# Input rows, router constants and gate weights of an RWKV layer requested at later points of the program

## The chip, the core and the metric

The kernel runs on one core of a Trainium2 chip. The metric is the device time of one execution in microseconds; lower is better. The core has five instruction streams that run side by side and meet through semaphores: TensorE (PE), VectorE (DVE), ScalarE (ACT), GpSimd (POOL) and SyncE (SP). Transfers between the device memory and the on-chip memory run on DMA engines; SP and POOL ask for nearly all of them here.

## The reference, cut to what matters

One inference step of a decoder of two layers. The tokens are 16 learned ones, 256 of a prompt and 8 x 8 of sampled sequences, 336 in all, each 1024 wide. The first layer is an RWKV-7 time mixing, a recurrence over a 64 x 64 state in each of 16 heads, followed by a mixture of 16 experts; the second is a differential attention followed by experts again.

```python
def _rwkv7_step(S, inp):
    r, w, k, v, a, b = inp
    sa = jnp.einsum('bhij,bhj->bhi', S, a)
    S = S * w[:, :, None, :] + sa[..., None] * b[:, :, None, :] + v[..., None] * k[:, :, None, :]
    return S, jnp.einsum('bhij,bhj->bhi', S, r)
...
    r = xr @ w_rkv[0]
    k = xk @ w_rkv[1]
    v = xv @ w_rkv[2]
    g = jax.nn.sigmoid(xg @ gw1) @ gw2
...
    out = (o.astype(x.dtype) * g) @ w_out
...
            x = _layernorm(DEEPNORM_ALPHA * x + h, post_ln[l, 0, 0], post_ln[l, 0, 1])
            x = _layernorm(DEEPNORM_ALPHA * x + _moe(x, router_w, router_b, moe_w_gate[l], moe_w_up[l], moe_w_down[l]),
                           post_ln[l, 1, 0], post_ln[l, 1, 1])
```

Three inputs of this matter here: the rows of x (needed once more for the residual `ALPHA * x + h`), the gate weights `gw2` (1024 columns on 128 rows) and the router's weights and constants.

## The kernel before, in words

Each engine's program is written out in full, in a fixed order; no scheduler moves anything. The parts around the change, with their times in the profile:

- The projections r, k and v (until about 139 us): 24 blocks of matmuls, counted by the semaphore `rkv_mm`. VectorE mixes neighbouring tokens from `xT`, the transposed input; `mix_ready` 48 says that the last mix is done. The tile `YT` lies in the same memory as `xT`, so rows of x can be loaded into `YT` only from then on.
- `sample_past` (line 916, from 140 us): 128 matmuls of 64 x 16 against the sampled sequences' states, which the trace shows as 256 records, since an f32 matmul is run in two passes. Their results are copied by ScalarE into `QS`.
- The recurrence in five chunks (from 149 us to 316 us): `front(k)` (line 929) transposes operands (line 944) and forms the products L, G and H, then come the levels of a triangular inverse, beside which pieces of the chunk before are run (`beside`, line 1053). `gh_mm` counts G and H, `o_mm` the outcomes; `o_mm` reaches `NCH` = 5 at the last outcome (`outcome`, line 1006).
- ScalarE copies the new states of the sampled sequences into two buffers `OUTS` (`wkvs_ready`), and POOL stores them, two stores for each of four pairs.
- Gates, group norm and the output projection (from 300 us). The gate products wait for `in_lora2` 48, the third load on that semaphore, which is `gw2` (line 1093). `z_ready` 8 says that the eight blocks going into the projection are done; SP's first loads of expert weights and POOL's load of gains wait for it.
- Router preparation on VectorE waits for `in_mconst` (line 2576) and the first residual for `in_rest` 80 (line 2448), the five loads of rows of x.

POOL's program is a line of waits and DMA requests: an entry whose wait isn't met holds all that follow. Its helper `ld` (line 652) issues a load and counts it on a semaphore.

Of the kernel before, what the change touches and what calls it, by code (L numbers as in the profile page):

```python
# [17 lines left out]
P = 128  # L18
D = 1024
NC = D // P  # L20
N_META, SEQ = 16, 256
TP = N_META + SEQ
SB, SS = 8, 8
TS = SB * SS
# [5 lines left out]
NCH = len(ORDER)  # L30
# [20 lines left out]
TAIL = TP - 2 * P  # L51
# [42 lines left out]
def after(stage, n):  # L94

    return n + (SHARED[stage][1] if stage in SHARED else 0)
# [50 lines left out]
def build(nc, I, O, const, at):  # L147
    ctx = ExitStack()
    with ctx:
        sems = {}  # L150

        def S(name):
            name = SHARED.get(name, (name, 0))[0]
            if name not in sems:
                sems[name] = ctx.enter_context(nc.semaphore(name))
            return sems[name]
# [9 lines left out]
        def cut(n, where=None):  # L166
            if where is not None:
                return A[:, where:where + n]
            v = A[:, top[0]:top[0] + n]
            top[0] += n  # L170
            assert top[0] <= ARENA, top
            return v
# [31 lines left out]
        YT = cut(3 * D)  # L204
        xT = chan(YT[:, 0:NC * T])
        YT = YT.rearrange("p (t n) -> p t n", t=3)
# [31 lines left out]
        gw2 = cut(1024)  # L238
# [199 lines left out]
        xp_rows = I["x_prompt"][0]  # L438
        xs_rows = I["x_sample"].rearrange("b s d -> (b s) d")
# [18 lines left out]
        def over(stage, n, k):  # L458

            for who, stages in OVER.items():  # L460
                at_ = 1
                for name, adds in stages:
                    if name == stage:
                        return S("o_" + who), sum(a for _, a in stages) * n + at_ + k
                    at_ += adds

        def overflow(eng, l, who, block, before, after_all, start=None):

            adds = sum(a for _, a in OVER[who])

            def skip(k, n):
                eng.wait_ge(S("o_" + who), adds * n + 1)
                eng.sem_inc(S("o_" + who), adds * k)

            more = NBLK - 1
            most = eng.value_load(cnt_i[0:1, E_:E_ + 1], min_val=0, max_val=T)
            with eng.If(most > SLOTS):
                before()
                with eng.Fori(0, E_) as i:
                    cnt = eng.value_load(cnt_i[0:1, bass.ds(i, 1)], min_val=0, max_val=T)  # L480
                    if start:
                        start(i)
                        eng.drain()
                    with eng.Fori(1, NBLK) as b:
                        n = NOV * l + more * i + b - 1
                        with eng.If(cnt + (CAP - SLOTS) > b * CAP):
                            block(i, b, n)
                        with eng.Else():
                            skip(1, n)
                after_all()  # L490
            with eng.Else():
                skip(NOV, NOV * l)
# [158 lines left out]
        def _(pool):  # L651
            def ld(dst, src, name):
                pool.dma_start(dst, src).then_inc(S(name), 16)
# [22 lines left out]
            for bp in range(4):  # L676
                for e in range(2):
                    ld(NAT[bp][64 * e:64 * e + 64, :].rearrange("p (h j) -> p h j", h=H),
                       sw[2 * bp + e, 0].rearrange("h i j -> i h j"), f"in_nat{bp}")
            pool.wait_ge(S("rkv_mm"), 24)  # L680
            ld(gw2, I["rwkv_g_w2"][0], "in_lora2")
            pool.wait_ge(S("mix_ready"), after("mix_ready", 48))
            ld(YT[0:N_META, 0, :], I["meta_tokens"], "in_rest")
            ld(YT[N_META:P, 0, :], xp_rows[0:P - N_META, :], "in_rest")
            ld(YT[:, 1, :], xp_rows[P - N_META:2 * P - N_META, :], "in_rest")
            ld(YT[0:TAIL, 2, :], xp_rows[2 * P - N_META:SEQ, :], "in_rest")
            ld(YT[TAIL:TAIL + TS, 2, :], xs_rows, "in_rest")

            for bp in range(4):
                pool.wait_ge(S("wkvs_ready"), after("wkvs_ready", 2 * (bp + 1)))  # L690
                for e in range(2):
                    pool.dma_start(O["new_wkv_sample"][2 * bp + e, 0].rearrange("h i j -> i h j"),
                                   OUTS[bp % 2][64 * e:64 * e + 64, :].rearrange("p (h j) -> p h j", h=H)
                                   ).then_inc(S(f"out_wkvs{bp % 2}"), 16)
            pool.wait_ge(S("gh_mm"), 2 * NCH)
            ld(gconst, cd[:, heads0:heads0 + 512], "in_rows")
            ld(mconst, cd[:, mconst0:mconst0 + nM], "in_mconst")
            ld(rw, I["router_w"].rearrange("(c p) n -> p c n", p=P), "in_mconst")
            ld(rbB, I["router_b"].unsqueeze(0).to_broadcast([P, E_]), "in_mconst")
# [2193 lines left out]
```

## Time and profile before

| | |
|---|---|
| median of 3 runs | 1121.48 us (1120.56 to 1124.5) |
| profiled execution | 1121.08 us |
| its span in the profile | 1119.4 us |
| TensorE busy | 1026.7 us (92%), 10373 matmuls, 10374 weight loads |
| VectorE busy | 533.0 us (48%) |
| ScalarE busy | 365.4 us (33%) |
| GpSimd busy | 66.6 us (6%) |
| mean granted clock of TensorE | 0.976 of full |

All times of rows are microseconds from the start of the span, which ends 1.7 us short of the execution's own time. A program's matmul shows as one or more matmul records (PE) and weight loads (PEld). In a timeline, rows of one kind are merged with their count; in brackets stands how long the engine was idle before and which instruction released it. In the chain of waits, "issue" is time in which the engine waited for nothing that the profile shows. The DMA share is the mean busy share of the core's 16 DMA engines.

### The profile page before, as it was taken

What the parts mean: (1) busy time and instruction counts of PE and PEld (TensorE: products, weight loads), DVE (VectorE), ACT (ScalarE), POOL (GpSimd) and SP (SyncE); (2) the same over time, 40 slices, a digit from 0 to 9 for tenths busy, and PEclk for the clock granted to TensorE, in tenths of its full rate; (3) what the DMA queues carried; (4) which work ended last, traced back from release to release, by engine and by line L of the source; (5) the groups of instructions that cost most, each with busy time, mean ns of one, the idle gap of its engine ahead of it and who ended that gap; (6) DMA issues with size and microseconds to landing.
All of it is one profiled execution on the core that took longest, in us unless ns stands there. A gap on an engine that the chain in (4) does not pass through costs nothing.

```text
span 1119.4 us, 23937 instructions
## 1 busy us (share of the span) xinstructions
PE 1026.7 (92%) x10373; PEld 709.1 (63%) x10374; DVE 533.0 (48%) x1055; ACT 365.4 (33%) x736; POOL 66.6 (6%) x101
## 2 busy tenths in 40 slices
PE   5999868899999999999998799989979999999994
PEld 4988868788867644544443799867657554444542
DVE  6866556656676921212123844485545712121215
ACT  3446434444442611111101634464334311111112
POOL 3002000011000000000000112012000000000000
PEclk9999979999999999999999899999979999999997
DMA  9713020013112999999999704356754499999992
GB/s 319 254 33 76 1 71 4 3 42 116 57 40 105 418 422 422 423 423 421 422 422 391 281 1 154 143 207 231 276 173 196 189 424 422 422 424 422 423 409 84
DMA packets 58110, 273.31 MB, mean 244 GB/s; under 512 B 5185, under 2 KB 7754, under 8 KB 33938
## 3 DMA queue, kind: packets, MB, share of 16 engines
q1 hardware_dynamic: 48112, 237.45, 52.8%
q0 software_dynamic: 9264, 33.97, 9.5%
q8 instruction: 85, 1.39, 0.5%
q10 hardware_dynamic: 626, 0.32, 0.1%
q14 instruction: 23, 0.19, 0.1%
HBM read 265.29 MB, written 6.46 MB: 243 GB/s over the span
## 4 chain that ended last, share of the span: by engine, by line
PE 76%; DVE 11%; DMA 6%; ACT 3%; issue 2%; DVEq 2%; ACTq 0%
PE ps L800 70%; DMA arena<-in_moe_w_up 3%; DMA arena<-in_moe_w_gate 3%; PE ps L944 1%; PE ps L1523 1%; ACT arena L1651 1%; DVE arena L2144 1%; DVE xtm_lo L2566 1%; DVE arena L2452 1%; PE ps L1223 1%; DMA arena<-in_const 1%; PE ps L1343 1%; ACT arena L1654 1%; DVE arena L2252 0%; DVE arena L2282 0%
## 5 line engine op out<-in xcount | busy, mean ns | idle before, releaser
L800 PE MATMUL ps<-arena 64*64 64x64 f32 (+12 forms) x7444 | 583.1, 319 | 33.2 <-issue 8.1
L800 PEld LDWEIGHTS ps<-arena 64*64 64x64 f32 (+5 forms) x7444 | 316.9, 137 | 271.5 <-issue 208.3
L1654 ACT COPY arena<-ps 128x512 f32<-128x512 f32 (+7 forms) x306 | 125.2, 430 | 300.0 <-PE ps L800 158.5
L2538 DVE TENSOR_TENSOR arena<-arena,ps 128x512 f32<-128x512 f32 x16 | 17.4, 1086 | 164.5 <-PE ps L800 164.5
L2549 DVE SCALAR_TENSOR_TENSOR yy_lo<-ps,arena,yy_hi 128x512 fp32r<-128x512 f32 x32 | 22.7, 747 | 123.0 <-ACT yy_hi L1651 123.0
L1651 ACT ACTIVATE arena<-ps,arena 128x256 f32<-128x256 f32 (+4 forms) x98 | 45.9, 504 | 108.2 <-PE ps L800 81.0
L1651 ACT ACTIVATE pw_hi<-arena 128x1024 fp32r<-128x1024 f32 x40 | 42.3, 1058 | 89.4 <-PE ps L800 89.4
L800 PE MATMUL ps<-px_hi,pw_hi 128*128 128x336 f32 x192 | 62.7, 327 | 3.0 <-DVE px_lo L2370 1.7
L800 PE MATMUL ps<-px_lo,pw_hi 128*128 128x336 f32 x192 | 61.0, 317 | 0.0
L800 PE MATMUL ps<-px_hi,pw_lo 128*128 128x336 f32 x192 | 60.8, 317 | 0.0
L1651 ACT ACTIVATE arena<-arena 128x1 f32<-128x1 f32 (+8 forms) x79 | 48.8, 650 | 19.5 <-DVE arena L2441 16.3
L1651 ACT ACTIVATE yy_hi<-ps,arena 128x512 fp32r<-128x512 f32 x32 | 20.5, 684 | 106.3 <-PE ps L800 106.3
L2359 DVE TENSOR_TENSOR pw_lo<-arena,pw_hi 128x1024 fp32r<-128x1024 f32 x24 | 29.4, 1225 | 42.8 <-ACT pw_hi L1651 42.7
L800 PE MATMUL ps<-yy_hi,sg 128*128 128x512 f32 (+1 forms) x96 | 40.4, 421 | 5.0 <-DVE arena L2525 2.7
L2523 DVE TENSOR_TENSOR arena<-arena,ps 128x512 f32<-128x512 f32 (+1 forms) x48 | 32.5, 684 | 23.1 <-PE ps L800 23.1
L800 PE MATMUL ps<-pw_hi,px_hi 128*128 128x512 f32 (+1 forms) x96 | 40.6, 423 | 3.0 <-DVE px_lo L2370 3.0
L800 PE MATMUL ps<-rx_hi_hi,pwr_hi 128*128 128x336 f32 x96 | 33.0, 344 | 10.6 <-ACT rx_hi_hi L1651 5.0
L2150 DVE TENSOR_TENSOR pwr_lo<-arena,pwr_hi 128x1024 fp32r<-128x1024 f32 x24 | 29.4, 1224 | 26.9 <-ACT pwr_hi L1651 26.6
L1651 ACT ACTIVATE arena<-ps 128x512 f32<-128x512 f32 (+2 forms) x19 | 10.9, 574 | 92.8 <-PE ps L800 92.8
L800 PE MATMUL ps<-pw_hi,px_lo 128*128 128x512 f32 (+1 forms) x96 | 39.1, 407 | 0.0
L800 PEld LDWEIGHTS ps<-px_hi,pw_hi 128*128 128x128 f32 x192 | 36.2, 189 | 4.5 <-issue 2.4
L800 PE MATMUL ps<-pw_lo,px_hi 128*128 128x512 f32 (+1 forms) x96 | 38.9, 406 | 0.0
(245 smaller groups left out, 1375.3 us busy)
## 6 DMA issues: line engine op xcount, KB each, us to landing
arena<-in_moe_w_gate SPq DMA_DIRECT2D x64, 1024.0 KB, 16.5
arena<-in_moe_w_up SPq DMA_DIRECT2D x64, 1024.0 KB, 19.4
arena<-in_moe_w_down SPq DMA_DIRECT2D x64, 1024.0 KB, 18.7
arena<-in_rwkv_w_rkv SPq DMA_DIRECT2D x5, 2048.0 KB, 20.8
arena<-in_w_kv_shared SPq DMA_DIRECT2D x4, 2048.0 KB, 20.2
arena<-in_cache_k POOLq DMA_DIRECT2D x16, 512.0 KB, 4.9
arena<-in_cache_v POOLq DMA_DIRECT2D x16, 512.0 KB, 5.6
arena<-in_rwkv_w_out SPq DMA_DIRECT2D x2, 2048.0 KB, 10.4
```

Source lines behind the costliest of these rows:

```text
L800: return pe.matmul(out, lhsT, rhs, start=start, stop=stop)
L944: m = pe.transpose(ps[:, b + hf, P * c:P * c + P], src[:, 4 * hf + c, o0:o0 + P], ident)
L1223: m = pe.transpose(ps[0:n, 4 + g % 4, P * c:P * c + P], X[:, 4 * hf + c, t0:t0 + n], ident)
L1343: m = pe.transpose(ps[:, 2, P * f:P * f + P], HH[:, P * f:P * f + P], ident)
L1523: m = pe.transpose(ps[:, 2 * g + hf, P * c:P * c + P], PGK[b % 4][:, g, P * (4 * hf + c):P * (4 * hf + c) + P], ident)
L1651: return act.activation(out, in_, func, **k)
L1654: return act.copy(out, in_)
L2150: tt(lo, w_in(L_RKV + n // 4)[:, :, P * (n % 4):P * (n % 4) + P], hi.bitcast(F32), ALU.subtract).then_inc(S("rw_lo"), 1)
L2359: tt(lo, w_in(L_KV + co // 4)[:, :, P * (co % 4):P * (co % 4) + P], hi.bitcast(F32), ALU.subtract).then_inc(S("pw_lo"), 1)
L2523: tt(YT[0:n, t, h], YT[0:n, t, h], ps[0:n, 6 + i % 2, :], ALU.add).then_inc(S("add_done"), 1)
L2538: tt(HH.rearrange("p (k q) -> p q k", k=NF), HS.rearrange("p (q k) -> p q k", k=NF), bank(3).rearrange("p (q k) -> p q k", k=NF), ALU.mult ...
L2549: stt(YY[ROWS[j]][1][:, h], bank(4 + hf), gsl, YY[ROWS[j]][0][:, h].bitcast(F32), ALU.mult, ALU.subtract).then_inc(S("yl_ready"), 1)
```

## The change

In POOL's program the load of `gw2` moves from behind the loads of the states to between the first and the second pair of stores of states. The five loads of rows of x move behind the load of `gconst`, with a wait for the last outcome (`o_mm` at `NCH`) in place of that for `mix_ready`. The router's constants, weights and bias stay behind them, and so come after that wait too. Two waits go.

```diff
-            pool.wait_ge(S("rkv_mm"), 24)
-            ld(gw2, I["rwkv_g_w2"][0], "in_lora2")
-            pool.wait_ge(S("mix_ready"), after("mix_ready", 48))
-            ld(YT[0:N_META, 0, :], I["meta_tokens"], "in_rest")
-            ld(YT[N_META:P, 0, :], xp_rows[0:P - N_META, :], "in_rest")
-            ld(YT[:, 1, :], xp_rows[P - N_META:2 * P - N_META, :], "in_rest")
-            ld(YT[0:TAIL, 2, :], xp_rows[2 * P - N_META:SEQ, :], "in_rest")
-            ld(YT[TAIL:TAIL + TS, 2, :], xs_rows, "in_rest")
-
             for bp in range(4):
                 pool.wait_ge(S("wkvs_ready"), after("wkvs_ready", 2 * (bp + 1)))
                 for e in range(2):
                     pool.dma_start(O["new_wkv_sample"][2 * bp + e, 0].rearrange("h i j -> i h j"),
                                    OUTS[bp % 2][64 * e:64 * e + 64, :].rearrange("p (h j) -> p h j", h=H)
                                    ).then_inc(S(f"out_wkvs{bp % 2}"), 16)
+                if bp == 0:
+                    ld(gw2, I["rwkv_g_w2"][0], "in_lora2")
             pool.wait_ge(S("gh_mm"), 2 * NCH)
             ld(gconst, cd[:, heads0:heads0 + 512], "in_rows")
+            pool.wait_ge(S("o_mm"), NCH)
+            ld(YT[0:N_META, 0, :], I["meta_tokens"], "in_rest")
...
+            ld(YT[TAIL:TAIL + TS, 2, :], xs_rows, "in_rest")
             ld(mconst, cd[:, mconst0:mconst0 + nM], "in_mconst")
             ld(rw, I["router_w"].rearrange("(c p) n -> p c n", p=P), "in_mconst")
             ld(rbB, I["router_b"].unsqueeze(0).to_broadcast([P, E_]), "in_mconst")
```

POOL's program before, from the last load of a state to the first three stores; `in_rwkv_g_w` of 128x1024 is `gw2`, and the waits named `stage_...` are stages of a shared semaphore:

```order
21 L653 DMA arena<-in_rwkv_g_w 128x1024 [waits rkv_mm]
22 L653 DMA arena<-in_meta_tokens 16x1024 [waits stage_dve]
23 L653 DMA arena<-in_x_prompt 112x1024
24 L653 DMA arena<-in_x_prompt 128x1024
25 L653 DMA arena<-in_x_prompt 16x1024
26 L653 DMA arena<-in_x_sample 64x1024
27 L692 DMA out_new_wkv_sample<-arena 64x16x64 [waits stage_act]
28 L692 DMA out_new_wkv_sample<-arena 64x16x64
29 L692 DMA out_new_wkv_sample<-arena 64x16x64 [waits stage_act]
```

The same place in the changed kernel, up to the second pair of stores:

```order
21 L683 DMA out_new_wkv_sample<-arena 64x16x64 [waits stage_act]
22 L683 DMA out_new_wkv_sample<-arena 64x16x64
23 L653 DMA arena<-in_rwkv_g_w 128x1024
24 L683 DMA out_new_wkv_sample<-arena 64x16x64 [waits stage_act]
25 L683 DMA out_new_wkv_sample<-arena 64x16x64
```

The six loads are gone from the start of the recurrence, and `gw2` now stands between two pairs of stores without a wait of its own. The end of the recurrence on POOL in the changed kernel, where before the row of `in_const` 128x512 (`gconst`) was followed at once by that of 128x275 (`mconst`):

```order
30 L653 DMA arena<-in_const 128x512 [waits gh_mm]
31 L653 DMA arena<-in_meta_tokens 16x1024 [waits o_mm]
32 L653 DMA arena<-in_x_prompt 112x1024
33 L653 DMA arena<-in_x_prompt 128x1024
34 L653 DMA arena<-in_x_prompt 16x1024
35 L653 DMA arena<-in_x_sample 64x1024
36 L653 DMA arena<-in_const 128x275
37 L653 DMA arena<-in_router_w 128x8x16
38 L653 DMA arena<-in_router_b 128x16
```

The five loads of rows stand ahead of the three of the router, and all eight behind a wait for the last outcome. No other engine's instructions move.

## Rows read from the trace of the kernel before

**Rows 1.** Page, part 3: the instruction queue's packets, MB and share.
```profile
q8 instruction: 85, 1.39, 0.5%
```

**Rows 2.** Chain of waits, 120 to 400 us: start us, us, what.
```profile
140.27 3.33 PE ps L800 x213
...
143.60 4.90 issue
...
149.95 3.60 PE ps L944 x16
...
285.52 1.90 PE ps L944 x16
...
295.88 0.98 issue
```

**Rows 3.** Timeline of GpSimd: start us, us, engine, line, operation [idle before].
```profile
138.88 0.76 POOL L653 DMA_DIRECT2D arena<-in_rwkv_g_w  x1 [35.48 <-PE ps L800]
...
229.32 1.71 POOL L692 DMA_DIRECT2D out_new_wkv_sample<-arena  x2 [87.09 <-ACT arena L1654]
...
233.21 1.82 POOL L692 DMA_DIRECT2D out_new_wkv_sample<-arena  x2 [2.17 <-ACT arena L1654]
```

**Rows 4.** Stretches of 0.5 us: length, PE busy (matmuls), granted clock, DMA share, GB/s.
```profile
145.00:145.50 0.50, 0.00 (x0) 0.62 1.01 401
...
147.00:147.50 0.50, 0.00 (x0) 0.50 0.25 57
...
155.00:155.50 0.50, 0.50 (x28) 0.64 0.00 0
...
165.50:166.00 0.50, 0.00 (x0) 0.60 0.00 0
```

**Rows 5.** Same, 228 to 239 us: PE, PEld, DVE, ACT, POOL, clock, DMA, GB/s.
```profile
235.00:235.50 0.50, 0.50 (x25) 0.36 (x26) 0.00 (x0) 0.48 (x2) 0.03 (x1) 1.00 0.98 180
```

**Rows 6.** Instruction queue in 0.1 us from 145.9, 234.0, 238.1, 294.5, 297.9, 335.3.
```profile
q8 instruction: 1, 0.02, 79.6%
...
q8 instruction: 1, 0.02, 88.4%
...
q8 instruction: 1, 0.02, 68.9%
...
q8 instruction: 1, 0.02, 60.0%
...
q8 instruction: 1, 0.02, 54.8%
...
q8 instruction: 1, 0.02, 57.4%
```

**Rows 7.** Timeline of all engines, 132 to 156 and 284 to 375 us.
```profile
145.11 0.76 DVE L2258 COPY arena<-arena 128x512 f32<-128x512 f32 x2
...
148.49 1.46 PE L800 MATMUL ps<-arena 64*64 64x16 f32 x43 [4.90 <-issue]
...
155.54 0.59 ACT L1654 COPY arena<-ps 128x512 f32<-128x512 f32 x1 [1.37 <-PE ps L800]
...
288.58 0.58 ACT L1654 COPY arena<-ps 128x512 f32<-128x512 f32 x1 [0.27 <-PE ps L800]
```

**Rows 8.** Stretches of 5 us: length, PE busy (matmuls), granted clock, DMA share, GB/s.
```profile
115.00:120.00 5.00, 2.37 (x16) 1.00 0.00 0
...
315.00:320.00 5.00, 5.00 (x52) 1.00 0.00 0
```

**Rows 9.** Timeline: readers of the moved tiles, and the copy of the last outcome.
```profile
305.48 1.00 ACT L1654 COPY arena<-ps 128x336 f32<-128x336 f32 x2 [0.67 <-PE ps L800]
...
315.35 0.27 ACT L1654 COPY arena<-ps 128x128 f32<-128x128 f32 x1 [1.94 <-PE ps L800]
...
359.54 0.28 DVE L2580 TENSOR_TENSOR arena<-arena 128x128 f32<-128x128 f32 x1
...
363.85 0.69 DVE L2452 SCALAR_TENSOR_TENSOR arena<-arena,ps 128x512 f32<-128x512 f32 x1 [2.76 <-PE ps L800]
```

More of the change, by code:

```diff
@@ L694, in _ @@
                                    ).then_inc(S(f"out_wkvs{bp % 2}"), 16)
+                if bp == 0:
+                    ld(gw2, I["rwkv_g_w2"][0], "in_lora2")
             pool.wait_ge(S("gh_mm"), 2 * NCH)
             ld(gconst, cd[:, heads0:heads0 + 512], "in_rows")
+            pool.wait_ge(S("o_mm"), NCH)
+            ld(YT[0:N_META, 0, :], I["meta_tokens"], "in_rest")
+            ld(YT[N_META:P, 0, :], xp_rows[0:P - N_META, :], "in_rest")
+            ld(YT[:, 1, :], xp_rows[P - N_META:2 * P - N_META, :], "in_rest")
+            ld(YT[0:TAIL, 2, :], xp_rows[2 * P - N_META:SEQ, :], "in_rest")
+            ld(YT[TAIL:TAIL + TS, 2, :], xs_rows, "in_rest")
             ld(mconst, cd[:, mconst0:mconst0 + nM], "in_mconst")
```

## The prediction

> **What bounds the kernel now.** I read the page first: TensorE is busy 92% of the span (table above), so whatever stops it moves the end, and the instruction queue carries 85 packets and 1.39 MB [rows 1]. The chain of waits comes next. Around 140 us it runs through TensorE alone: 213 matmul records, then 4.90 us of "issue" (a wait for nothing that the profile shows), then the last 43 records of the same group [rows 2, 7]. Nothing on VectorE or ScalarE is waited for there, so the question is what the "issue" is.
>
> The timeline of GpSimd shows the five x loads and the gate weights issued from 138.88 us on [rows 3]. Their sizes are 512 KB for the weights and 64, 448, 512, 64 and 256 KB for the rows, 1.86 MB in all. The view by stretches shows when their traffic ends, near 147.5 us: the DMA share is 1.01 at 145.0 and 0.25 at 147.0 [rows 4]. The instruction queue has a single packet in the whole stall, at 145.9 us, and TensorE starts again at 148.49, 2.6 us later [rows 6, 7].
>
> My reading: TensorE runs out of instructions, and the refill stands behind the loads. The page gives 10,373 matmuls and 10,374 weight loads on 85 packets, so about 122 matmuls with their weight loads per packet. A second restart calibrates an undisturbed refill: "issue" of 0.98 us from 295.88 ends at 296.86 [rows 2], and the next packet is at 297.9 [rows 6], 1.0 us on. I take that as the time from request to packet. From the packet at 294.5 to the restart at 296.86 it is 2.4 us. So a refill takes 3.4 us where nothing is in its way.
>
> That second "issue" was itself no late refill: the packet at 294.5 minus 1.0 puts the request at 293.5, and from there to 295.88 the block of 122 matmuls was used up in 2.4 us, one less than a refill takes. So I book nothing for the router constants that leave this place, although their loads are issued just before it.
>
> The second price is the clock. In the stall the granted clock falls from its full level (2.4 GHz) to half (1.2 GHz): 0.62 in the half microsecond from 145.0, and on its way back at 0.64 in that from 155.0 [rows 4]. TensorE works 7 us at half level after it restarts.
>
> **What the change does, part by part.**
>
> *Loads leave 139 to 142 us: the stall shrinks.* The records before the stall run at 3.33 us / 213 = 15.6 ns. 122 of them take 1.9 us, so the refill was asked for at 143.60 - 1.9 = 141.7. Undisturbed it would be used at 141.7 + 3.4 = 145.1. TensorE would then stand 1.5 us, not 4.9: gain 3.4 us. Bounds: 0, if the packet was late for another reason; 4.9, if the wait goes altogether.
>
> *The clock stays up.* Three pieces of work ran at half level. The last 43 matmuls of the group: 1.46 us [rows 7] against 43 x 15.6 ns = 0.7, so 0.8. The 16 transposes of L944: 3.60 us against 1.90 at full level [rows 2], so 1.7. The 64 matmul records up to the copy of LM: from 153.56 to 155.54 is 2.0 us; at full level from 287.42 to 288.58 is 1.2 us [rows 2, 7], so 0.8. Sum 3.3 us. Does a stall of 1.5 us leave the clock alone? Between 115 and 120 us TensorE is busy 2.37 of 5 us and the clock stays 1.00 [rows 8], so I take the whole 3.3. Bounds: 0 (it falls all the same) and 3.3 + 1.7 (a second fall, at 165.5 [rows 4], comes just before the transposes of the next step, and could go when its timing shifts; they would save the 1.7 again). What is late next: VectorE's two copies end at 145.87 [rows 7]; it then waits for TensorE's L matmuls, which come near 149. So it doesn't take the gain back.
>
> *Gate weights between the first stores of states.* GpSimd issues the first two stores at 229.32 for 1.71 us and is idle until 233.21 [rows 3]; one issue of 0.76 us fits, nobody behind it is later. The data is another matter: 512 KB at about 400 GB/s is 1.3 us, from about 232.5, beside the end of the first stores. A refill packet is at 234.0, the next at 238.1 [rows 6]. The second was asked for at 237.1, when TensorE began a new block; the first was usable at 234.0 + 2.5 = 236.5, so there is 0.6 us to spare. I take 0.9 us of delay, which costs 0.3. Bounds: 0; and 3.3 us of delay, as the packet at 145.9 had (142.7 expected), which costs 2.7 us and the clock's 3.3. The reader of the weights is the gate product whose copy is at 305.48 [rows 9], 70 us on: hidden, and if that cover went, it would cost the landing time, 4.5 us.
>
> *Rows of x at the last outcome.* The last outcome ends at 315.35, where ScalarE copies it [rows 9]. Eight issues follow (five rows, router constants, weights, bias) at 0.5 to 0.9 us each, about 5 us; the data is over by about 323. TensorE has 52 matmuls in 315 to 320 and no DMA beside it [rows 8]; after the outcome its next refill packet is at 335.3 [rows 6], so none falls into the traffic. The router weights are read at 359.54, the rows at 363.85 [rows 9]: 36 us of cover. At nothing. Without the cover the rows would cost about 8 us, issue and landing. The loads of the expert weights wait for z_ready, which comes after the whole of the output projection's gates, when the new traffic is gone. The wait added to GpSimd has behind it only these loads, the gains (which wait for z_ready anyway) and the prompt's states. Bounds: 0, and 1 us if ScalarE's or VectorE's own refill there is late.
>
> **Sum.** 3.4 + 3.3 - 0.3 = 6.4 us. The profiled execution took 1121.08 us with a span of 1119.4; it would be 1114.7. The median of the timed runs is 0.4 us above it, so 1115.1 us. All that follows 150 us starts by counts, not by time of day: expert loads wait for z_ready and the matmuls, so the gain should pass through the two stages in which the DMA is the limit.
>
> **A rule that speaks against this.** The trace has 1.39 MB / 85 = 16.4 KB per packet [rows 1]. The Trainium skill, page "Runtime: NRT & Kernel Launch", section "Instruction fetch mechanics", says that an engine's instructions are refilled in 16 KiB blocks over a DMA queue of the sequencer's own while the current block runs, and that crossing a block is mostly hidden. The size agrees with the trace. By its second half a refill with a free queue costs nothing and the stall would go from 4.9 to 0. The 0.98 us at 295.88 with a packet that was not late speaks for the smaller gain. As a mechanism of this kernel I carry it below as the third rival.
>
> **Rivals.**
> 1. *The clock falls all the same.* For it: 0.8 us of idleness ahead of the group and 1.5 us in its midst stand close together, and the second fall came in idleness too [rows 4]. Against it: 2.6 us of idleness near 117 did not bring one [rows 8]. Time: gain 3.4 - 0.3 = 3.1, so 1118.4 us.
> 2. *The stall isn't the loads'.* The packet could be late by its own queue or by TensorE's order of requests. For it: no row shows when a request is made. Against it: the packet falls just in the tail of the traffic, and others come 1.0 us after a restart. Time: as before, 1121.5 us.
> 3. *The whole stall goes*, because the refill is early enough once the queue is free: 4.9 + 3.3 - 0.3 = 7.9, so 1113.6; and 1111.9 if the second fall of the clock goes as well.
> 4. *Slower: the refill at 234 stands behind the gate weights and both pairs of stores.* The stores move some 180 GB/s with the engines full [rows 5], 1.05 MB in 5.9 us, and the weights 1.3 us more: 7.2 us late, 6.6 us of stall after the 0.6 to spare, 3.3 for the clock, 9.9 in all, less the 6.7 gained: 1124.7 us. It decides from a delay of 4.0 us on. Against it: in the kernel before, the packet passed beside the same stores [rows 6], and 1.86 MB of backlog cost the packet at 145.9 only 3.3 us.
>
> **How the numbers follow.** Forecast 1115.1, chance 0.50, its own range 1113.6 to 1116.8 (the refill shorter or longer by half a microsecond, the cost at 234 between 0 and 1, a microsecond for the clock). Rival 1 0.20, rival 2 0.14, rival 3 0.12, rival 4 0.04. The range of 8 in 10 is 1112 to 1121: it takes in rivals 1 and 3 and the lower edge of rival 2. What a measurement of this kernel can tell from no change is 0.3%, 3.4 us, so the border is 1118.1. Faster: 0.50 + 0.12 + somewhat under half of rival 1 (0.09) = 0.71. Same: the rest of rival 1 and rival 2, 0.25. Slower: 0.04.
>
> **What would show it.** Right: in the stretch 139 to 150 us no software traffic, the instruction packet near 142.7, "issue" of about 1.5 us after some 213 records, clock 1.00 through 155, L944 at 1.9 us; the transposes of L944 after the gate weights' landing at most 0.3 us later than the shift; VectorE's first use of the rows at the same distance from z_ready as before. Wrong: an "issue" of 4 us or more with an idle DMA (rival 2); half clock after a short stall (rival 1); a new "issue" of over a microsecond near 230 (rival 4).

## The result: the time after, and the profile after

| | before | after |
|---|---|---|
| median | 1122.39 us (1120.56 to 1124.5, 9 runs) | 1119.49 us (1117.17 to 1122.0, 9 runs) |
| ratio, 95% interval | | 0.9972, 0.9960 to 0.9984 |
| profiled execution, span | 1121.08, 1119.4 | 1122.0, 1120.2 |

The changed kernel is 2.9 us faster, less than half of the 6.4 us that were forecast, and by less than the 0.3% (3.4 us) that the prediction set as the border of "faster". A second series with the changed kernel gave 1119.63 us (12 runs) and a ratio of 0.998 (0.9968 to 0.9992). The profiled execution is the longest of its nine (1122.0 us), so stages are compared here, not spans. Two corrections to the text ahead of the prediction: the recurrence has six steps, not five, the sampled sequences' one and five of the prompt, and `NCH` is 6. And the trace shows two records for each of the 128 matmuls of `sample_past`, not why there are two. No term of the sum hangs on either.

The chain of waits of the changed kernel answers [rows 2]: start us, us, what.

```profile
142.44 3.33 PE ps L799 x213
145.77 1.05 issue
146.82 0.87 PE ps L799 x43
147.69 1.90 PE ps L943 x16
...
163.28 3.31 PE ps L943 x16
...
228.14 1.90 PE ps L943 x16
...
293.33 0.98 issue
```

The "issue" inside the group of 64x16 matmuls is 1.05 us instead of 4.90, the last 43 records run at full level (0.87), and so do the 16 transposes (1.90). In this profile the forecast holds up to here (the stall even shorter than the 1.5 us expected); only the transposes of the next step are still at 3.31. The 0.98 us at 293.33 stands where 295.88 stood, as long as before.

The timeline of GpSimd (start us, us, engine, line, operation, idle before) answers [rows 3] and shows that the change does what it says.

```profile
224.13 1.66 POOL L683 DMA_DIRECT2D out_new_wkv_sample<-arena  x2 [120.14 <-ACT arena L1653]
225.78 0.57 POOL L653 DMA_DIRECT2D arena<-in_rwkv_g_w  x1
228.03 1.85 POOL L683 DMA_DIRECT2D out_new_wkv_sample<-arena  x2 [1.67 <-ACT arena L1653]
...
313.32 0.53 POOL L653 DMA_DIRECT2D arena<-in_meta_tokens  x1 [23.56 <-PE ps L799]
```

The stretches (length, PE, PEld, DVE, ACT and POOL busy with counts, granted clock, DMA share, GB/s) answer [rows 4] and [rows 8].

```profile
146.00:146.50 0.50, 0.00 (x0) 0.00 (x0) 0.50 (x2) 0.00 (x0) 0.00 (x0) 1.00 0.00 0
155.00:155.50 0.50, 0.50 (x50) 0.50 (x44) 0.42 (x2) 0.08 (x1) 0.00 (x0) 1.00 0.00 0
165.50:166.00 0.50, 0.50 (x4) 0.50 (x3) 0.00 (x0) 0.37 (x1) 0.00 (x0) 0.50 0.00 0
115.00:120.00 5.00, 2.54 (x17) 2.27 (x15) 4.85 (x10) 1.67 (x3) 0.00 (x0) 1.00 0.00 0
120.00:125.00 5.00, 4.83 (x22) 4.86 (x23) 3.46 (x11) 0.00 (x0) 0.00 (x0) 0.67 0.00 2
315.00:320.00 5.00, 4.60 (x37) 2.38 (x35) 3.09 (x5) 2.94 (x8) 2.93 (x5) 1.00 1.00 282
```

No traffic is left beside the stall (DMA share 0.00 at 146.0). New is the half level (1.2 GHz) after 120 us: 22 matmuls in the five microseconds where the profile of the kernel before has 37:

```profile
120.00:125.00 5.00, 5.00 (x37) 4.98 (x36) 2.93 (x9) 1.46 (x4) 0.00 (x0) 1.00 0.00 2
```

So far this is one profile against one.

### The profile page after: what moved, and what is told of

Read it like the earlier page. It is cut to its first block, busy times and chain, and to the rows that moved or that the text cites. A ratio compares the mean times of both kernels' runs of the same rounds, so it can differ in the third digit from the quotient of the medians.

```text
span 1120.2 us, 23937 instructions
## 1 busy us (share of the span) xinstructions
PE 1030.7 (92%) x10373; PEld 707.8 (63%) x10374; DVE 533.1 (48%) x1055; ACT 365.7 (33%) x736; POOL 66.6 (6%) x101
## 3 DMA queue, kind: packets, MB, share of 16 engines
q1 hardware_dynamic: 48112, 237.45, 52.9%
q8 instruction: 85, 1.39, 0.5%
## 4 chain that ended last, share of the span: by engine, by line
PE 77%; DVE 10%; DMA 6%; ACT 3%; issue 2%; DVEq 2%; ACTq 0%
PE ps L799 71%; DMA arena<-in_moe_w_up 5%; PE ps L1522 1%; PE ps L943 1%; ACT arena L1650 1%; DVE xtm_lo L2565 1%; DMA arena<-in_const 1%; DVE arena L2451 1%; PE ps L1222 1%; ACT arena L1653 1%; PE ps L1342 1%; DVE arena L2143 0%; DVE arena L2282 0%; DVE arena L2281 0%; DVE arena L2251 0%
## 5 line engine op out<-in xcount | busy, mean ns | idle before, releaser
L799 PEld LDWEIGHTS ps<-arena 64*64 64x64 f32 (+5 forms) x7444 | 313.7, 137 | 274.1 <-issue 218.4
L2548 DVE SCALAR_TENSOR_TENSOR yy_lo<-ps,arena,yy_hi 128x512 fp32r<-128x512 f32 x32 | 22.7, 747 | 123.0 <-ACT yy_hi L1650 123.0
L2522 DVE TENSOR_TENSOR arena<-arena,ps 128x512 f32<-128x512 f32 (+1 forms) x48 | 32.5, 684 | 22.8 <-PE ps L799 22.8
## 6 DMA issues: line engine op xcount, KB each, us to landing
arena<-in_moe_w_up SPq DMA_DIRECT2D x64, 1024.0 KB, 19.6
```

The source lines that it names most:

```text
L799: return pe.matmul(out, lhsT, rhs, start=start, stop=stop)
L2522: tt(YT[0:n, t, h], YT[0:n, t, h], ps[0:n, 6 + i % 2, :], ALU.add).then_inc(S("add_done"), 1)
L2548: stt(YY[ROWS[j]][1][:, h], bank(4 + hf), gsl, YY[ROWS[j]][0][:, h].bitcast(F32), ALU.mult, ALU.subtract).then_inc(S("yl_ready"), 1)
```

## The stages over many profiles

Both kernels were profiled again, the kernel before six times in all and the changed one four times, and every experiment once; the same milestones were read from each timeline. "Start" is from the fourth 128x336 matmul, near 19.6 us, to the group of 64x16 (the expectations below call it the first), "stall" the "issue" within the group, "A" from the group's start to the second step's transposes, "B" from there to the fourth step's, "C" from there to the sixth and last step's, "D" from there to VectorE's first residual. The last column says when the clock fell to half in or after the group: before its stall began, during it, or after TensorE had restarted.

| profile | start | stall | A | B | C | D | clock falls |
|---|---|---|---|---|---|---|---|
| before | 120.7 | 4.9 | 27.8 | 65.2 | 52.2 | 78.4 | during |
| before_a | 120.7 | 3.3 | 26.2 | 66.2 | 52.8 | 79.0 | before |
| before_b | 120.7 | 2.8 | 25.9 | 65.1 | 53.8 | 77.4 | before |
| before_c | 122.2 | 3.7 | 26.4 | 65.8 | 52.6 | 79.0 | before |
| before_d | 122.2 | 2.9 | 26.0 | 65.6 | 52.3 | 78.2 | before |
| before_e | 120.7 | 2.8 | 25.9 | 66.2 | 53.6 | 79.2 | before |
| after | 122.5 | 1.1 | 20.8 | 64.8 | 54.8 | 78.7 | not |
| after_again | 122.2 | 0.2 | 23.0 | 65.3 | 52.8 | 78.7 | before |
| after_c | 122.3 | 0.7 | 23.3 | 65.4 | 53.7 | 78.7 | before |
| after_d | 122.2 | 0.8 | 22.3 | 66.1 | 53.0 | 78.2 | after |
| x_only | 120.7 | 1.3 | 22.8 | 65.5 | 51.7 | 78.5 | after |
| gw_only | 120.7 | 1.3 | 24.3 | 64.9 | 55.2 | 78.8 | after |
| x139 | 122.2 | 3.8 | 26.4 | 64.4 | 53.5 | 78.7 | during |
| gw_late | 122.1 | 1.0 | 22.4 | 65.6 | 52.9 | 78.4 | after |
| spin | 122.2 | 0.4 | 23.1 | 63.5 | 52.5 | 79.1 | before |
| spin2 | 123.0 | 1.5 | 22.8 | 63.4 | 52.9 | 77.3 | after |
| spin3 | 120.7 | 1.3 | 23.9 | 62.8 | 52.9 | 77.5 | during |
| spin4 | 120.6 | 1.2 | 22.6 | 62.8 | 51.8 | 78.6 | after |

Means of the six profiles of the kernel before and the four of the changed one: stall 3.4 to 0.7 (gain 2.7), A 26.4 to 22.4 (gain 4.0), start 121.2 to 122.3 (loss 1.1), C 52.9 to 53.6 (loss 0.7); B gains 0.2, D nothing. Together 2.4 us at the first residual.

That these 2.4 us lie near the 2.9 us of the timed runs proves little, as the table ends at a third of the span. From the first residual to the end it is 755.8 us in the mean before (755.3 to 756.9) and 757.3 after (756.3 to 758.6), so 1.4 us of the gain are gone again in these profiles. The larger part goes behind 725 us, where the clock is longer at half level: these are the stretches in the profile before, then in the one after.

```profile
720.00:740.00 20.00, 15.72 (x103) 12.77 (x101) 13.23 (x54) 10.28 (x51) 6.91 (x13) 0.91 0.67 258
```

```profile
720.00:740.00 20.00, 16.13 (x98) 13.09 (x97) 14.01 (x54) 10.94 (x54) 6.93 (x13) 0.83 0.77 284
```

The mean clock of 0.83 stands in all four profiles of the changed kernel, in gw_only, in x139 and in one of six of the kernel before; in all others it is 0.91 or 1.00. Whether it belongs to the change isn't shown.

## Experiments

In each diff the base is the changed kernel unless it says otherwise. Ratios are to the kernel before, run in the same series.

**The two parts alone.** x_only moves only the rows of x, with the router's constants behind them:

```diff
+            pool.wait_ge(S("rkv_mm"), 24)
+            ld(gw2, I["rwkv_g_w2"][0], "in_lora2")
             for bp in range(4):
...
-                if bp == 0:
-                    ld(gw2, I["rwkv_g_w2"][0], "in_lora2")
```

> Only the five loads of rows of x (and with them the router's three) move to the last outcome; the gate weights stay at about 139 us. Theory A (refills: the changed kernel's gain was reached near 150 us and partly lost again between 228 and 283 us, where the gate weights stand among the stores): 512 KB stay ahead of the refill at 141.7, so its packet comes at 142.7 to 143.5 and the stall there is 1.0 to 2.5 us; no issue of 0.6 us near 237; 1 to 2 us faster than the changed kernel, so 4 to 5 us below the kernel before (ratio 0.9955 to 0.9965). Theory B (clock: the full 6.4 us was gained, and falls of the clock at other idle places took the rest): the refills between 228 and 283 us change nothing, ratio as the changed kernel's, 0.997.

gw_only leaves the rows of x at their first place and moves the gate weights:

```diff
+            pool.wait_ge(S("mix_ready"), after("mix_ready", 48))
+            ld(YT[0:N_META, 0, :], I["meta_tokens"], "in_rest")
...
             pool.wait_ge(S("gh_mm"), 2 * NCH)
             ld(gconst, cd[:, heads0:heads0 + 512], "in_rows")
-            pool.wait_ge(S("o_mm"), NCH)
...
```

> Only the gate weights move to behind the first pair of stores; the rows of x stay at about 139 us. 1.34 MB stay ahead of the refill. Theory A: the stall at about 143.6 stays at 3.5 to 4.5 us and the clock still falls, the issue near 237 appears: ratio 0.999 to 1.001. Theory B: the same stall, ratio 0.999. If the stall is under 2 us although 1.34 MB stand ahead of it, the size of the backlog isn't what delays the refill, and the order of the queues is.

Measured: x_only 1120.66 us, ratio 0.9982 (0.9969 to 0.9995); gw_only 1120.49 us, 0.9975 (0.9963 to 0.9987). Theory A of x_only (0.9955 to 0.9965) missed: without the gate weights among the stores it isn't faster than the changed kernel, which had 0.998 in the same series. gw_only isn't what its expectation says. With the gate weights their wait for `rkv_mm` 24 had gone, and that wait had held the rows too. `mix_ready` 48 is met far earlier, so the rows were asked for at 103.7 us, right behind the states (timeline of GpSimd, gw_only):

```profile
97.15 6.54 POOL L653 DMA_DIRECT2D arena<-in_state_wkv  x8 [42.63 <-PE ps L799]
103.68 0.53 POOL L653 DMA_DIRECT2D arena<-in_meta_tokens  x1
104.20 1.76 POOL L653 DMA_DIRECT2D arena<-in_x_prompt  x3
105.95 0.51 POOL L653 DMA_DIRECT2D arena<-in_x_sample  x1
```

So it had no traffic at 140 us either, and its stall of 1.3 us fits. x139 puts the wait back, for what gw_only was meant to be (base gw_only):

```diff
+            pool.wait_ge(S("rkv_mm"), 24)
             pool.wait_ge(S("mix_ready"), after("mix_ready", 48))
             ld(YT[0:N_META, 0, :], I["meta_tokens"], "in_rest")
...
```

> The rows of x issued near 139 us, behind the wait for the last projection block as in the kernel before, the gate weights among the stores. 1.34 MB ahead of the refill, between the 0.5 MB with which the packet came 2.4 us after the group's first matmul and the 1.86 MB with which it came 5.6 us after it. If the delay follows the backlog, the packet is at 4.3 to 4.8 us and the stall 3 to 4 us; if only the gate weights ahead of the rows delay it, it is at 2.4 and the stall 1.3.

Measured (one profiled execution, 1124.88 us): a stall of 3.8 us with 1.34 MB of rows ahead. The rows were asked for at 140.60 us instead of 103.68, with the same gate weights behind them:

```profile
140.60 0.74 POOL L653 DMA_DIRECT2D arena<-in_meta_tokens  x1 [37.04 <-PE ps L800]
```

The stall therefore goes with the backlog: the packet of the instruction queue comes 1.8 to 2.0 us after the group's start with none (144.4 for a group from 142.44), 2.4 with the 0.5 MB of x_only, 4.3 in x139, and 4.2 to 5.6 with the 1.86 MB of the kernel before. TensorE restarts 2.2 to 2.8 us after the packet in all of them. That the long stall is the loads' is shown; that it grows in proportion to their size is not, as 1.34 MB brought 3.8 us and 1.86 MB 2.8 to 4.9.

**The changed kernel and the kernel before, again.**

> The changed kernel once more, to see which parts of its profile repeat. Theory A: the issue of 1.05 us after 213 records, 0.6 us after the gate weights' load and the larger issues between 263 and 277 us repeat to within 0.2 us. Theory B: the falls of the clock near 120, 162 and 192 us repeat; if they do not, they are chance and belong to both kernels. Ratio 0.997 in any case.

> The kernel before once more, for its profile alone. If the loads delay the refill by their place in the queues, the stall after 213 records repeats at 4.5 to 5.3 us, with the refill's packet 5.3 to 6.0 us after the group's first matmul (5.6 in the first profile). If that profile was a chance, the stall is under 2 us here. The clock: if its falls are chance, one near 118 us is as likely here as in the changed kernel.

> The kernel before a third time, same expectation. The stretch from the group's first matmul to the first residual took 223.6 us in the first profile and 219.2 and 219.8 in two profiles of the changed kernel; if these are the kernels' own, this and the other repeat lie within 1.5 us of 223.6.

> The kernel before a fourth time: stall 2.8 to 4.9 us, refill's packet 4.2 to 5.6 us after the group's first matmul, half clock from 145 us. Three profiles of it show no fall near 120 us; if one comes here, that fall is chance, and no part of the change.

> The changed kernel a third time, for its profile. Theory D (the clock falls somewhere in the sparse first stage in nearly every execution, so removing the stall does not remove a fall): the clock falls between 143 and 148 us although the stall is under 1.4 us, and from the group's first matmul to the second chunk's transposes it takes 22 to 23.5 us. Theory E (the fall goes with the stall, the two profiles differ by chance): no fall there, 20.8 us. Near 120 us: if the fall there belongs to this kernel, it is here again and the group starts 122 us after the first matmul; if it is chance, 120.7 is as likely.

> The changed kernel a fourth time, same expectation as the third. The stall after the group's first part is 0.2 to 1.4 us by every theory; the gate weights among the stores make the two chunks that follow take 52.8 to 54.8 us against 52.2 to 53.8 in three profiles of the kernel before.

> The kernel before, once more. If the fall of the clock near 120 us belongs to the changed kernel's kind: none here, 120.7 us from the first 128x336 matmul to the group. If it is chance: it may come, then 122.2. In both, a stall of 2.8 to 4.9 us in the group of 64x16 and the half clock behind it; 1122.4.

> The kernel before, a further time: the same two cases as for before_d. With both it is the sixth profile of this kernel; two falls would make three of six and chance the likelier, none would make one of six against seven of seven.

Measured (after_again 1119.63 us, reported above; of the others one execution each): before_a 1122.26, before_b 1119.72, before_c 1124.73, after_c 1120.91, after_d 1120.34, before_d 1121.06, before_e 1122.34. Two things fell here. First, the stall of 4.90 us [rows 2] was the longest of six (2.8 to 4.9). Second, the clock fell in all profiles of the changed kernel but the first, and mostly not in the stall. The first profile of the changed kernel didn't repeat either: its stall of 1.05 us was to come back within 0.2 and was 0.24 in after_again, and its wait of 0.60 us near 237 us wasn't there. The chain of waits of before_e shows its group and stall:

```profile
140.03 4.07 PE ps L800 x213
144.09 2.78 issue
146.88 1.47 PE ps L800 x43
148.34 3.60 PE ps L944 x16
```

And its stretches of half a microsecond (columns as above):

```profile
141.50:142.00 0.50, 0.50 (x48) 0.50 (x44) 0.50 (x2) 0.00 (x0) 0.49 (x1) 1.00 1.03 426
142.00:142.50 0.50, 0.50 (x44) 0.50 (x38) 0.50 (x2) 0.36 (x1) 0.00 (x0) 0.83 1.32 443
142.50:143.00 0.50, 0.50 (x28) 0.50 (x27) 0.50 (x2) 0.48 (x3) 0.00 (x0) 0.50 0.81 188
```

The fall is at 142.3, while TensorE works without a gap; the stall begins only at 144.09. Records per half microsecond go from 48 to 28, and the 213 records take 4.07 us instead of 3.33. The same without loads, in after_c, whose stall begins at 145.67:

```profile
143.50:144.00 0.50, 0.50 (x48) 0.50 (x43) 0.50 (x2) 0.06 (x1) 0.00 (x0) 1.00 0.17 33
144.00:144.50 0.50, 0.50 (x45) 0.50 (x41) 0.50 (x2) 0.49 (x2) 0.00 (x0) 0.89 0.00 0
144.50:145.00 0.50, 0.50 (x29) 0.50 (x27) 0.50 (x2) 0.49 (x2) 0.00 (x0) 0.50 0.00 0
```

Over all 18 profiles the clock fell before the stall began in 8, during it in 3, after the restart in 6, and once not at all. A cause can't come after its effect: in those 8 the stall didn't bring the fall. The first profiles of the two kernels were the two that could mislead most: in the one the fall came in the stall, in the other there was none.

**Gate weights later still.** gw_late:

```diff
-                if bp == 0:
-                    ld(gw2, I["rwkv_g_w2"][0], "in_lora2")
             pool.wait_ge(S("gh_mm"), 2 * NCH)
+            ld(gw2, I["rwkv_g_w2"][0], "in_lora2")
```

> As the changed kernel, but the gate weights are loaded after the last chunk's G and H products, just ahead of gconst, instead of among the stores. Theory A: no issue near 237, so 0.6 us and what follows from it less; the issue near 294 grows from 1.0 to at most 2 us, as the weights go just ahead of that refill; net 0.5 to 2 us faster than the changed kernel, ratio to before 0.9955 to 0.9968. Theory B: ratio 0.997, no difference to the changed kernel. Rival: the stall near 294 takes the clock down, then it is slower than the changed kernel by 2 us.

Measured: 1119.34 us, 0.9965 (0.9952 to 0.9977). With the weights among the stores the two refills behind the fourth step's transposes are at 231.2 and 235.2 (step from 228.07), so 3.1 and 7.1 us behind its start; in gw_late at 231.0 and 235.1 for a step from 230.19, 0.8 and 4.9, just as in the kernel before (234.0 and 238.1 for 233.25 [rows 6]). The second refill is what TensorE waits for in the changed kernel, and again 2.3 us lie between packet (235.2) and restart (timeline):

```profile
237.49 3.24 PE L799 MATMUL ps<-arena 64*64 64x64 f32 x106 [0.60 <-issue]
```

This wait was 0.60 us in the profile after, 0.88 in after_c, 1.14 in gw_only, 0.20 in x139, none in after_again and after_d, none in gw_late and before. The whole step costs more than this wait. From the fourth step's transposes to the fifth's it is 26.3 us in all twelve profiles that have no gate weights among the stores, and 27.4, 26.5, 27.5 and 26.3 in the four of the changed kernel, 28.0 in gw_only, 27.1 in x139: 0.7 us in the mean of the changed kernel. The "issue" near 294 us didn't grow with the weights ahead of it (0.97 us). By profile, gw_late is the better order; the timed difference to the changed kernel is inside the intervals.

**Idle matmuls in the gaps.** Base for these is gw_late. spin adds four f32 matmuls of 384 columns into a free bank while TensorE waits for VectorE ahead of the second step:

```diff
+                if k == 1:
+                    pe.wait_ge(S("mv_ready"), 1)
+                    for _ in range(4):
+                        mm(ps[:, 5, 0:384], ident, common[:, 0:384])
                 front(k)
```

> As gw_late, with four idle-filling f32 matmuls of 128 x 384 into a free bank ahead of the second chunk's transposes, where TensorE otherwise stands until VectorE's operands come. Theory C (the clock falls because TensorE stands there, and costs 1.4 to 1.7 us in the transposes that follow): the clock stays 1.00 from 155 to 175 us, these transposes take 1.9 us instead of 3.3 to 3.6, and the kernel is 1 to 2 us faster than gw_late. Rival: the matmuls end after the operands are there, and their instructions bring the refill forward: no gain, or up to 1 us slower.

Measured: 1117.88 us, 0.9956 (0.9940 to 0.9971). From the second step's transposes to the third's it took 36.17 us instead of 38.53. The transposes themselves, first in gw_late, then in spin (chain of waits):

```profile
164.55 3.39 PE ps L942 x16
167.94 2.31 PE ps L798 x97
```

```profile
165.27 1.97 PE ps L942 x16
167.24 2.76 PE ps L798 x105
```

The clock in 165 to 170 us was 0.75 and is 1.00. These 1.4 us are the second fall, for which the prediction named a bound of 1.7, and they came with filled idleness, not with the loads. The rest of the 2.4 us fits a further fall of the clock inside this step, which is gone too; the same stretch in gw_late, then in spin:

```profile
195.00:198.00 3.00, 3.00 (x56) 3.00 (x58) 0.93 (x2) 1.96 (x2) 0.00 (x0) 0.50 0.00 0
```

```profile
195.00:198.00 3.00, 2.39 (x79) 2.25 (x74) 2.38 (x4) 2.44 (x3) 0.00 (x0) 1.00 0.00 0
```

It repeats: the second step's transposes take 1.97 us in all four profiles with these matmuls and 3.2 to 3.7 in the other fourteen, and B is 62.8 to 63.5 us against 64.4 to 66.2. The timed ratios of spin and gw_late overlap, so the gain is read from the profiles.

spin2 adds three more at the projection's block 16:

```diff
+                    if n == 16:
+                        for _ in range(3):
+                            mm(ps[:, 0, 0:384], ident, common[:, 0:384])
```

> As spin, with three more filling matmuls where TensorE stands 2.6 us for the third projection's operands, near 117 us. Theory C: the clock stays 1.00 from 115 to 130 us; the group then starts 120.3 to 120.8 us after the first matmul, not 122.2; 1.5 us faster than spin, ratio 0.993 to 0.996. Rival: the fillers end after the operands are there or bring a refill forward, then the same as spin or 0.5 us slower.

Measured: 1116.6 us, 0.9938 (0.9917 to 0.9960), but the three were misplaced: the idleness of 2.6 us near 117 us stands ahead of block 20. It stayed, the clock fell behind it, and the group started 0.8 us later. The ratio says nothing of the idea; its interval overlaps spin's. spin3 has them in the right place (base spin):

```diff
+                    if n == 20:
+                        pe.wait_ge(S("rkv_ev"), 17)
+                        for _ in range(4):
+                            mm(ps[:, 0, 0:384], ident, common[:, 0:384])
```

> The kernel spin (changed order of loads, gate weights late, four idle matmuls ahead of the second transposes) with four more f32 matmuls of 384 columns, 0.64 us each, in the 2.6 us of idleness ahead of the projection's block 20, near 117.4 us. They write a free bank that the next block overwrites; the block starts when its weights are ready at 120.0, so at most 0.1 us later. Theory A (the idleness brings the fall near 120): the clock stays 1.00 there, and from the first 128x336 matmul to the group of 64x16 it is 120.7 us instead of 122.2: gain 1.5, median 1116.4. Theory B (the fall comes by the work of the whole stage, the idleness is only where it shows): it falls all the same, or later, and the stage stays at 122.2: 1117.9.

Measured: 1116.75 us, 0.9944 (0.9923 to 0.9966). In its stretches TensorE is busy nearly throughout and the clock stays:

```profile
115.00:120.00 5.00, 4.96 (x23) 3.58 (x23) 4.75 (x11) 1.40 (x2) 0.00 (x0) 1.00 0.00 0
120.00:125.00 5.00, 5.00 (x37) 4.98 (x36) 3.00 (x9) 1.39 (x3) 0.00 (x0) 1.00 0.01 2
```

Start is 120.7 instead of 122.2, the 1.5 us that theory A gave. But four of the six profiles of the kernel before have 120.7 with the idleness unfilled, and so have x_only, gw_only and, with 120.6, spin4: one profile fits theory A and doesn't prove it.

spin4 (base spin) has one such matmul in the 0.8 us ahead of the group of 64x16:

```diff
                 pe.wait_ge(S("past_ready"), after("past_ready", 1))
+                pe.wait_ge(S("rkv_ev"), 21)
+                for _ in range(1):
+                    mm(ps[:, 0, 0:384], ident, common[:, 0:384])
                 pe.wait_ge(S("nat_ev"), after("nat_ev", 8))
```

> The kernel spin with one more f32 matmul of 384 columns (0.64 us) in the 0.82 us of idleness ahead of the group of 64x16; the short stall inside the group stays. Theory A (idleness ahead of the group brings the fall between 144 and 150): the clock stays 1.00 through 155, the transposes that follow take 1.9 us instead of 3.4 to 3.6, and from the group's start to the second transposes it is 20.8 us instead of 23.1: median 1115.6. Theory B (the stall in the midst of the group does it): 0.50 again near 147, 22 to 23 us, 1117.9. Theory C (neither; the 64x16 matmuls themselves are thin work): 0.50 again, in part before the stall begins.

Measured: 1116.63 us, 0.9951 (0.9926 to 0.9976). The timeline shows the gap closed (the group follows within 0.1 us, merged in one row with the added matmul), the stall of 1.23 us still there, and the transposes at half level:

```profile
140.10 4.21 PE L798 MATMUL ps<-arena 128*128 128x384 f32 x213
145.55 0.88 PE L798 MATMUL ps<-arena 64*64 64x16 f32 x45 [1.23 <-issue]
146.35 3.56 PE L945 MATMUL ps<-arena 128*128 128x128 f32 x16
```

Theory A, that the idleness ahead of the group is what it takes, fails: filled, the clock falls all the same, at 146.5. Theory B, that the stall is what it takes, fails by the eight falls ahead of it. But either may do it alone in some executions: in spin4 the stall came before the fall, and in the eight the idleness did. Theory C, that the 64x16 matmuls themselves bring the fall, isn't shown either. In the profile after, the same group ran behind the same idleness (0.82 us) and with a stall of 1.05 us, and the clock stayed. In spin4 the whole group ran at full level, as its last 45 records in 0.88 us show, and the fall came behind it, while C expected it in part before the stall. No kernel here ran the group in another shape or without its stall. What brings the fall stays open.

All four spin kernels do work whose result nothing reads, and they are the fastest here. Of them, spin3 and spin4 have the lowest figures with the added matmuls in the places intended; the intervals don't tell them apart.

## Why the prediction missed, step by step

**What bounds the kernel: right.** The long "issue" in the group goes with the loads ahead of it, and the instruction queue's packet precedes each restart; x_only, x139 and the packets' distances show it. The measured 1.8 to 2.0 us from the group's start to the packet agree with the 2.4 us that were worked out (142.7 for 140.27) to within 0.6.

**The stall, forecast 3.4 us, measured 2.7.** The mechanism held; the size was off at both ends. 4.90 us was the longest of six between 2.8 and 4.9 (mean 3.4, so 1.5 less to gain), and what is left is 0.7 in the mean, not 1.5. From the group's start to TensorE's restart it was 8.2 us in the profile that the prediction had, 6.9 to 7.4 in the other five, and 4.2 to 4.6 after: by this count 2.9 us are gained. The stall alone shows less, as a clock that falls early slows the matmuls ahead of it (213 records in 4.07 us instead of 3.33 in before_e), and they then reach the wait later.

**The clock stays up, forecast 3.3 us: this step failed.** The prediction took the stall as the cause because the fall stood inside it [rows 4], and took a short stall as harmless because 2.6 us of idleness near 117 us had left the clock at 1.00 [rows 8]. That row didn't repeat: in ten of the 18 profiles the clock falls between 119.7 and 121.7 us, right behind this idleness. Measured: of the 4.0 us gained in A, 2.7 are the stall, and 1.3 are left for the clock; of these most come from the one profile without a fall (20.8; the other three average 22.9 with the clock at half for the transposes). So 2.0 us of the forecast weren't there. Rival 1, "the clock falls all the same", is what happened in three of four profiles, and its 1118.4 us is the nearest of the forecasts to 1119.49. That its time is near is in part luck, as other terms were off as well. Its reason, that two pieces of idleness stand close together, isn't needed: spin4 took one of them away, and the fall came before the other in eight profiles. What brings the fall is open.

**Gate weights among the stores, forecast 0.3 us of cost, measured 0.7.** The mechanism held, and the term was too small. The packets were not 0.9 but 0.9 to 2.4 us late; the wait that came of it was 0.60, 0, 0.88 and 0 in the four profiles, 0.4 in the mean, and the step in which it stands took 26.9 us instead of 26.3. That is nearly all of what stage C lost. The waits at 263 to 276 us are no part of it: the first of them is 1.00 to 1.47 us in the six profiles before and 0.55 to 1.39 in the four after.

**Rows of x at nothing: right.** VectorE's first use is at the same place behind the projection. The time from the last step's transposes to the first residual (D) is 78.5 in the mean before and 78.6 after; the eight issues run from 313.32 to 317.94. The readers of the timeline after:

```profile
357.27 0.28 DVE L2579 TENSOR_TENSOR arena<-arena 128x128 f32<-128x128 f32 x1
...
361.59 0.69 DVE L2451 SCALAR_TENSOR_TENSOR arena<-arena,ps 128x512 f32<-128x512 f32 x1 [2.76 <-PE ps L799]
```

Both stand 2.3 us earlier than in [rows 9], and the idleness of 2.76 us ahead of the second is the same and still TensorE's.

**Not in the prediction: 1.1 us lost at the start.** The fall near 120 us was in all four profiles of the changed kernel and in gw_late, spin, spin2 and x139, in two of six of the kernel before, and not in x_only, gw_only and spin4; spin3 filled the gap. Between the kernel before and the changed one no instruction of TensorE, VectorE or ScalarE differs, and the DMA share there is 0.00 in both. Whether it belongs to the change stays open: x_only and spin4, which share the late rows, speak against it, and the falls in before_c and before_d show that it comes by chance too. It is 1.1 us of the 3.5 us missing.

**The gain passes through the rest: not borne out by the profiles.** The prediction let everything that follows 150 us start by counts and pass the gain on. By the mean start times of VectorE's instructions the changed kernel is 2.3 us ahead at the first residual and still so near 540 us (0.2 of the 2.4 us are lost ahead of the first milestone), and its span ends 0.9 us earlier. Spans vary from 1118.0 to 1123.0 us in the profiles before and from 1118.6 to 1120.2 after, so they don't settle it, and the 2.9 us of the timed runs are the figure for the whole.

**The third rival and the page.** The stall didn't go altogether. In the Trainium skill, page "Runtime: NRT & Kernel Launch", section "Instruction fetch mechanics", crossing a block is mostly hidden. With a free queue the traces here have 0.2 to 1.5 us of waiting in this group, so it isn't quite hidden where a block of 122 small matmuls is used up in 1.9 us.

**The sum, put right.** 2.7 (stall) + 1.3 (clock) − 0.7 (gate weights) − 1.1 (start) + 0.2 (stage B, not explained) = 2.4 us at the first residual. The timed runs have 2.9 us for the whole kernel, with an interval of 1.8 to 4.5.

## What to carry to other kernels

A wait with no releaser in a dense run of small matmuls can be TensorE's own instruction refill, as here; look for the instruction queue's packet and for bulk loads issued just ahead of it, and move those to a stage of large matmuls. Before a fall of the clock is booked as the price of a stall, compare the two start times in half-microsecond stretches, and in more than one profile: events of this kind vary from execution to execution by as much as the change is worth. And when a wait is removed, ask which later instructions it had been holding by their order.

## What was not expected of the hardware

- TensorE's clock fell while it was busy without a gap in 64x16 matmuls: at 142.3 in before_e, 2.3 us into the group and 1.8 us ahead of the stall.
- A refill's packet behind 1.86 MB of loads comes 4.2 to 5.6 us after the group's start instead of 1.8 to 2.0; from packet to restart it is 2.2 to 2.8 us whatever the queue's load.
- Four f32 matmuls of 384 columns in an idle stretch left the clock at full level for the transposes behind it, in four of four profiles: 1.97 us instead of 3.39, and 2.4 us in that step.
